# Token-by-token first norm, half groups at other units, later modulation groups and side loads moved

### What does this kernel compute?

```python
mod = (silu(c) @ ada_w + ada_b)          # [2048] -> 9 vectors of 2048, per sequence (9 sequences)
sh1, sc1, gt1, sh2, sc2, gt2, sh3, sc3, gt3 = mod
h = rmsnorm(x, g1) * (1 + sc1) + sh1
x = x + 0.5 * gt1 * swiglu(h, f1g, f1u, f1d)      # d_ff 5504
h = rmsnorm(x, g2) * (1 + sc2) + sh2
...                                               # w_in, RG-LRU heads, windowed attention, w_out
x = x + gt2 * (concat(lru_out, attn_out) @ w_out)
h = rmsnorm(x, g3) * (1 + sc3) + sh3
x = x + 0.5 * gt3 * swiglu(h, f2g, f2u, f2d)
y = rmsnorm(x, final)                             # outputs: y, conv, lru and key/value states
```

### What does the change do?

1. The first norm: ACT squares x as it came (tokens on partitions) with a sum along the row, takes Ln and Exp of the three sums per partition; DVE multiplies the identity by them, and PE spreads them over the partitions with three matmuls of `ones`. The 16 squares and the 16 sums on POOL over the turned x go away, and `turn_x` stands once behind each of 14 mod units and not twice behind each of 8.
2. In the passes and the first down units, the halves of the two groups stand in front of units 2, 4, 5 and 6 (counted from 0) and not of 0, 2, 4 and 6; units 0 and 1 run before group 2. Groups 10 and 11 are in the first eight down units; group 12 and all later ones move one place on, two into the tail, none into the last down.
3. POOL's side loads (sinks, tables, cached keys and values, gates, copies of the cache) no longer start together after 13 groups but one after another after 14, 16, 18, 20, 22 and 24 groups.
4. POOL prepares the first sample tokens with the norm first and scale and shift behind it. The identity is loaded first.

```diff
-SUM_AT = MODS + 1
-SET_UP = 2
+TURN_AT = 2
+HALF_AT = {2: (0, 0), 4: (0, 4), 5: (1, 0), 6: (1, 4)}
+SET_UP = 3
...
                 if with_mod:
                     with sp.Fori(1, 4) as c:
-                        chunk(u0, c * 12, c, c * 6 + 7, True, True)
-                    u = tail(u0 + 4 * CH_U)
-                    with sp.Fori(0, 4) as i:
-                        up_pair(u, i * 2, 4 * CB * P + i * (2 * P), i + 31)
+                        chunk(u0, c * 12, c, c * 6 + 6, True, True)
+                    u = tail(u0 + 4 * CH_U, 30)
+                    with sp.Fori(0, 3) as i:
+                        up_pair(u, i * 2, 4 * CB * P + i * (2 * P), i + 32)
...
-            for u in range(4):
+            for u in range(48):
+                if u % 8 in HALF_AT and u < 40:
+                    odd, first = HALF_AT[u % 8]
+                    head_group(u // 8 * 2 + 2 + odd, range(first, first + 4))
+                if u in (44, 46):
+                    head_group(12, range((u - 44) * 2, (u - 44) * 2 + 4))
                 head_unit(u)
-            head_group(2, range(MODS))
...
+            def spread_rstd():
+                pe.wait_ge(diag_ready, 1)
+                for t in range(3):
+                    n = P if t < 2 else SAMP
+                    last = mm(psum[:, 5, t * P:t * P + n], ones[0:n, :], diag[0:n, t, 0:n], start=True, stop=True)
+                last.then_inc(rstd_spread, 1)
+
             pe.wait_ge(x_in, 3 * 16)
+            for k in range(TURN_AT):
+                turn_x(k)
+            pe.wait_ge(c_ready, 1)
             for u in range(FIRST):
-                if u < MODS:
-                    turn_x(2 * u)
-                    turn_x(2 * u + 1)
-                if u == 0:
-                    pe.wait_ge(c_ready, 1)
                 mod_unit(u % MODS, u // MODS)
-                if u == MODS - 1:
+                if u + TURN_AT < KB:
+                    turn_x(u + TURN_AT)
+                if u == MODS - 2:
                     turn_parameters()
+                if u == MODS:
                     pe.wait_ge(prm_ready, 1)
                     mod_turn(0)
-                if u == SUM_AT:
-                    sum_of_squares(0)
+                if u == MODS + 1:
+                    spread_rstd()
             mod_turn(1)
...
             for q in range(QUARTERS):
-                first, second = 2 * q + 2, 2 * q + 3
                 for i in range(8):
-                    if i % 2 == 0:
-                        for n in range(4):
-                            mod_unit(i % 4 * 2 + n, first if i < 4 else second)
+                    if i in HALF_AT:
+                        half_group(i, 2 * q + 2)
                     quarter_unit(q, i)
-                    if i == 2:
-                        mod_turn(first)
-                    if i == 6:
-                        mod_turn(second)
...
-            for k in range(KB):
-                square(k, 0, dve_freed, k + 1)
+            act.wait_ge(x_in, 3 * 16)
+            squares = h_hi[:, :, :].rearrange("p k n -> p (k n)")
+            more = h_lo[:, :, :].rearrange("p k n -> p (k n)")
+            for t in range(2):
+                run(squares[:, t * D:(t + 1) * D], x_tok[:, t, :], ACT.Square, accum_out=ssq[:, t:t + 1])
+            chain(run(more[0:SAMP, 0:D], x_tok[0:SAMP, 2, :], ACT.Square, accum_out=ssq[0:SAMP, 2:3]))
+            chain(run(ssq, ssq, ACT.Ln, bias=eps, scale=1.0 / D))
+            run(ssq, ssq, ACT.Exp, scale=-0.5).then_inc(tok_rstd, 1)
             copy_group(0)
+            act.wait_ge(rstd_spread, 1)
+            run(rstd, psum[:, 5, 0:T], ACT.Copy).then_inc(rstd_ready, 1)
             split(0)
...
-            add_squares(0)
-            samples(0, 1, 0)
-
-            pool.wait_ge(mod_used, 13 * MODS)
+            first_samples()
+
+            pool.wait_ge(mod_used, 14 * MODS)
             pool.dma_start(sinks, io['attn_sinks'].broadcast_to((P, NH))).then_inc(sinks_in, 16)
             pool.dma_start(tables, io['tables']).then_inc(tables_in, 16)
+            pool.wait_ge(mod_used, 16 * MODS)
             load_cached_keys(0)
+            pool.wait_ge(mod_used, 18 * MODS)
             load_cached_values(0)
+            pool.wait_ge(mod_used, 20 * MODS)
             load_gates(0)
-            for new, old in (('k_sample', 'cache_k_win'), ('v_sample', 'cache_v_win')):
+            for n, (new, old) in enumerate((('k_sample', 'cache_k_win'), ('v_sample', 'cache_v_win'))):
+                pool.wait_ge(mod_used, (22 + 2 * n) * MODS)
                 pool.dma_start(io[new][0, :, 0:WIN - DS].rearrange("b s h d -> b (s h d)"),
                                io[old][0, :, DS:WIN].rearrange("b s h d -> b (s h d)")).then_inc(cache_stored, 16)
```

More of the change, by code:

```diff
@@ L197, in build @@
         sq, at = carve(at, 2, T)
+        diag = work[:, at - 2 * T - T:at - 2 * T - T + 3 * P].rearrange("p (t n) -> p t n", n=P)
         mod_raw_2, ffn_end = carve(at, MODS // 2, UNIT)
@@ L260, in build @@
         sink_pick = small[:, 74:78]
+        ssq = small[:, 42:45]
         eps = small[:, 78:79]
@@ L396, in chunk, with tail @@
                         down_eight(u, turns + i * 2, c * CB, i * (CB * P), group + 4 + i if mod_down else None)
-                def tail(u):
+                def tail(u, group):
                     for s in range(TAIL):
@@ L402, in tail @@
                             u += 1
+                            if group is not None and s > 0:
+                                mod_load((s - 1) * 4 + n, group + 1, group + 1)
                     for n in range(KB // 2):
@@ L405, in tail @@
                         u += 1
+                        if group is not None and n >= 4:
+                            mod_load(2 * n - 8, group + 2, group + 2)
+                            mod_load(2 * n - 7, group + 2, group + 2)
                     return u
@@ L442, in _ @@
             head_group(1, range(MODS))
-            for u in range(4):
-                head_unit(u)
-            head_group(2, range(MODS))
[L446 to L458, removed]
+            for u in range(48):
[4 more added lines that the diff above has]
+                    head_group(12, range((u - 44) * 2, (u - 44) * 2 + 4))
+                head_unit(u)
             ffn(U_F1, io['ffn1_w_gate'][0], io['ffn1_w_up'][0], io['ffn1_w_down'][0], True)
@@ L563, in sum_of_squares, with half_group @@
             def sum_of_squares(n):
-                pe.wait_ge(summed, n * KB + KB)
+                pe.wait_ge(summed, n * KB)
                 mm(psum[:, B_NORM, 0:T], ones, sum_sq, start=True, stop=True).then_inc(ms_ready, 1)
+            def spread_rstd():
[4 more added lines that the diff above has]
+                last.then_inc(rstd_spread, 1)
             pe.wait_ge(x_in, 3 * 16)
+            for k in range(TURN_AT):
+                turn_x(k)
+            pe.wait_ge(c_ready, 1)
             for u in range(FIRST):
-                if u < MODS:
-                    turn_x(2 * u)
-                    turn_x(2 * u + 1)
-                if u == 0:
-                    pe.wait_ge(c_ready, 1)
                 mod_unit(u % MODS, u // MODS)
-                if u == MODS - 1:
+                if u + TURN_AT < KB:
+                    turn_x(u + TURN_AT)
+                if u == MODS - 2:
                     turn_parameters()
+                if u == MODS:
                     pe.wait_ge(prm_ready, 1)
                     mod_turn(0)
-                if u == SUM_AT:
-                    sum_of_squares(0)
+                if u == MODS + 1:
+                    spread_rstd()
             mod_turn(1)
+            def half_group(i, group):
+                odd, part = HALF_AT[i]
+                for n in range(4):
+                    mod_unit(part + n, group + odd)
             def quarter_unit(q, i):
@@ L594, in quarter_unit @@
                         last = products(bank(g + m), u, j, 2 * P, m * P, h_hi[:, k, :], h_lo[:, k, :], j == 0, j == Q - 1)
+                    if j == 1 and i in (4, 6):
+                        mod_turn(2 * q + i // 2)
                 last.then_inc(unit_done, 1)
             for q in range(QUARTERS):
-                first, second = 2 * q + 2, 2 * q + 3
                 for i in range(8):
-                    if i % 2 == 0:
-                        for n in range(4):
-                            mod_unit(i % 4 * 2 + n, first if i < 4 else second)
+                    if i in HALF_AT:
+                        half_group(i, 2 * q + 2)
                     quarter_unit(q, i)
-                    if i == 2:
-                        mod_turn(first)
-                    if i == 6:
-                        mod_turn(second)
             def project(u, turns, g, gturns, h0, freed_before=0):
@@ L672, in chunk, with down_with_groups @@
                     return u + KB, g + KB
[L674 to L680, removed]
+                def down_with_groups(u, g, group):
+                    for n in range(KB):
+                        if n in HALF_AT:
```

(123 more changed lines are left out.)

32 lines of the change are left out of this document (10 added, 22 removed).

### Where does the old version spend its time?

How to read it: one execution, slowest core, us unless ns; L and a number is a source line. 1 busy time by engine, 2 the same in 40 slices (tenths; PEclk the granted TensorE clock), 3 DMA queues, 4 the chain that set the end, 5 groups by cost and what they waited for, 6 DMA issues and landing times.

```text
span 2437.8 us, 45806 instructions
## 1 busy us (share of the span) xinstructions
PE 2368.3 (97%) x17250; PEld 2263.0 (93%) x17250; DVE 1205.5 (49%) x2072; ACT 878.0 (36%) x1175; POOL 167.2 (7%) x195
## 2 busy tenths in 40 slices
PE   7999899999999999998999897999999999999998
PEld 3888899999999999997999897999999999999997
DVE  3565334434533454357676646354454454455444
ACT  3232222222222232234566634333333333333234
POOL 3000000000000000022031212000000000000002
PEclk9999999999999999999999998999999999999999
DMA  9999988888889858863443453554554554554552
GB/s 321 356 332 348 309 250 255 257 258 255 258 266 275 266 148 251 253 186 110 139 138 114 122 151 94 153 155 138 153 156 138 152 155 140 150 155 144 151 152 86
DMA packets 688437, 480.89 MB, mean 197 GB/s; under 512 B 15349, under 2 KB 611977, under 8 KB 687993
## 3 DMA queue, kind: packets, MB, share of 16 engines
q1 hardware_dynamic: 686416, 473.36, 64.8%
q0 software_dynamic: 1776, 6.26, 0.8%
q10 hardware_dynamic: 162, 0.14, 0.0%
HBM read 476.53 MB, written 5.13 MB: 198 GB/s over the span
## 4 chain that ended last, share of the span: by engine, by line
PE 90%; DVE 4%; ACT 2%; DMA 2%; issue 1%; POOL 0%; SPq 0%; DVEq 0%; POOLq 0%; ACTq 0%
PE ps L519 28%; PE ps L521 27%; PE ps L520 27%; PE ps L530 5%; PE ps L505 1%; DVE lo L1237 1%; DMA raw<-in_ffn_w_gate 1%; DMA mod_raw<-in_ada_w 1%; DVE h_lo L1283 1%; DVE work L1272 0%; ACT hi L917 0%; DVE work L1524 0%; DVE work L1570 0%; DVE work L1526 0%; PE ps L565 0%
## 5 line engine op out<-in xcount | busy, mean ns | idle before, releaser
L519 PE MATMUL ps<-h_hi,hi 128*128 128x320 f32 x3456 | 1083.5, 314 | 31.8 <-DVE lo L1237 15.2
L520 PE MATMUL ps<-h_lo,hi 128*128 128x320 f32 x3456 | 1072.8, 310 | 0.0
L521 PE MATMUL ps<-h_hi,lo 128*128 128x320 f32 x3456 | 1072.8, 310 | 0.0
L1237 DVE TENSOR_TENSOR lo<-raw,hi 128x1024 fp32r<-128x1024 f32 (+1 forms) x608 | 730.8, 1220 | 496.2 <-ACT hi L917 493.3
L917 ACT ACTIVATE hi<-raw 128x1024 fp32r<-128x1024 f32 (+1 forms) x608 | 623.8, 1049 | 943.4 <-PE ps L521 843.1
L519 PEld LDWEIGHTS ps<-h_hi,hi 128*128 128x128 f32 x3456 | 653.5, 189 | 52.0 <-issue 29.9
L520 PEld LDWEIGHTS ps<-h_lo,hi 128*128 128x128 f32 x3456 | 653.8, 189 | 0.7
L521 PEld LDWEIGHTS ps<-h_hi,lo 128*128 128x128 f32 x3456 | 653.4, 189 | 0.0
L519 PE MATMUL ps<-a_hi,hi 128*128 128x320 f32 x1376 | 426.8, 310 | 1.3 <-DVE a_lo L1391 1.3
L521 PE MATMUL ps<-a_hi,lo 128*128 128x320 f32 x1376 | 425.2, 309 | 0.0
L520 PE MATMUL ps<-a_lo,hi 128*128 128x320 f32 x1376 | 425.1, 309 | 0.0
(11 more groups left out here) (206 smaller groups left out, 913.0 us busy)
## 6 DMA issues: line engine op xcount, KB each, us to landing
raw<-in_ffn_w_gate SPq DMA_DIRECT2D x172, 512.0 KB, 4.1
raw<-in_ffn_w_up SPq DMA_DIRECT2D x172, 512.0 KB, 5.1
raw<-in_ffn_w_down SPq DMA_DIRECT2D x160, 512.0 KB, 4.8
mod_raw<-in_ada_w SPq DMA_DIRECT2D x144, 512.0 KB, 8.0
work<-in_ada_w SPq DMA_DIRECT2D x144, 512.0 KB, 8.2
raw<-in_w_in SPq DMA_DIRECT2D x56, 512.0 KB, 3.8
raw<-in_w_out SPq DMA_DIRECT2D x32, 512.0 KB, 3.9
raw<-in_ffn_w_down SPq DMA_DIRECT2D x16, 384.0 KB, 3.0
```

Of the source, the lines that this page charges most:

```text
L519: mm(out, w_hi, r_hi, start=first, stop=False)
L520: mm(out, w_hi, r_lo, start=False, stop=False)
L521: return mm(out, w_lo, r_hi, start=False, stop=last)
L1237: v.tensor_tensor(lo_slot(u)[:, 0:n], raw_slot(u)[:, 0:n], hi_slot(u)[:, 0:n], ALU.subtract).then_inc(lo_done, 1)
```

### How fast was the old version?

| what | value |
|---|---|
| median of 3 | 2438.03 us (2436.48 to 2438.07) |
| the profiled execution | 2439.62 us, span 2437.8 us |
| PE busy | 2368.3 us (97%) |
| PEld (weight load, beside PE) | 2263.0 us (93%) |
| DVE, ACT, POOL busy | 1205.5, 878.0, 167.2 us |
| granted TensorE clock, mean | 0.987 |
| HBM read | 476.53 MB |

### What was expected?

PE was taken to set the end, busy from 60 us except where data is missing. 2438 - 11 (side loads) + 1.5 (opening) + 1 (DMA) = 2429.5, stated as 2428 us since the opening could do better; range 2419 to 2436.

### Did it help?

Change in run time: +2.2%.

| | before | after |
|---|---|---|
| median | 2438.05 us | 2491.45 us |
| ratio | | 1.022 (95% interval 1.0204 to 1.0236) |
| span of the profiled execution | 2437.8 us | 2491.4 us |
| granted clock, mean | 0.987 | 0.980 |
| PE busy | 2368.3 us | 2381.2 us |

The kernel became 53 us slower, not 10 us faster. Nearly all of it is lost ahead of 300 us. The first SiLU behind the first chunk starts at 347.6 us and at 298.1 us before: 49.5 us later, although one group of 8 mod units (two half groups of 1.93 us, 3.9 us) has been left for later. From there to the end the loss grows by 4.1 us, about the price of that group.

A forecast was written before the change was run, and what follows sets the result against it.

The forecast's parts named there:

- the 12.6 us lost at 260 to 320 us: At POOL's side loads: PE loses 12.6 us, 9.0 of them idle, the rest clock at 0.91; spreading the loads gains 11.
- six more mod units between transposes: Opening: six more units at 0.54 us each add 3.2 us; group 1 done near 47 us, not 44.7.
- a path of about 5 us: Opening, behind group 1: path to first product shortens from 7.6 to about 5 us; first product at about 52 us as before.
- the opening costs 1 to 2 us net: Opening: half a group, 1.9 us, now comes behind the first product; net cost 1 to 2 us, summed as 1.5.
- the moved halves keep PE's work: Passes: moved groups and moved halves leave PE's work unchanged.
- three half groups in a row cost 1 us of DMA: Passes, in front of units 4, 5 and 6: more asked of already full DMA at once; 1 us allowed.
- The strongest way to the other side: Lumped half groups starve PE some 3 us each pass, clock falls, stall at 262 us only moves on: 2441 us.

### Why was the prediction wrong?

The measured outcome, 53 us slower (2438.05 to 2491.45 us), has one main cause: the new place of the half groups' loads in SyncE's single order of issues. With nothing changed but the place of these loads, each half group issued four units later, the changed kernel took 2435.4 us, 56 us less, and PE's waits between 60 and 330 us fell from 48.3 to 5.8 us.

The mechanism is a chain through three engines that each work in a fixed order. A half group has only its own slots, and they come free when PE has used the same half of the group before. The change put the load of the odd group's second half directly in front of that of unit 6, while its slots come free only in front of unit 4. ACT and DVE, however, split unit 6 behind unit 2, four units ahead of PE. So both stood until a load had come that could not even be issued yet: ACT waited 113.3 us for weights between 60 and 300 us, against 29.4 us before, 22.4 of these at the side loads. Behind the late split stood what PE needs at once, DVE's sums, which free banks, and ACT's copy of the group, for which PE stood up to 9.9 us in the middle of unit 4. PE's waits there came to 48.3 us where one of 9.0 us had been. The DMA share fell from 1.02 to 0.78 between 60 and 300 us and the granted clock from 0.98 to 0.89. Moving this one half group's loads behind units 6 and 7 gave back 33.8 of the 53.4 us (2457.7 us). It is the lateness of these splits at the moment when PE needs what follows them that costs, not ACT's waiting as such: in that kernel ACT still waited 101.3 us for weights, but PE's waits had fallen to some 20 us.

The Trainium skill, "Perfetto Trace Analysis", Tensor Engine Instruction, says that ACT, DVE and GpSimd are strict FIFO. The traces agree: the 0.37 us copy, ready to run since PE's mod units ended near 73.4 us, began only at 84.45 us, behind two splits.

The rival, that the copy and the turn in the middle of a unit were badly placed and the loads harmless, fell. With the copy two units earlier and the loads left alone, PE no longer waited for it, and the kernel still took 2474.4 us; PE then waited 23.4 us for sums. The early copy is worth some 17 us there (one run); with the loads four units later PE did not wait for the copy at all, though it stood in its late place.

Point by point:

- That the 12.6 us lost at 260 to 320 us come from the side loads, and that 11 of them are gained: right. With only the side loads spread, the kernel took 2425.75 us, 11.8 us less, with PE busy in all of 250 to 300 us at clock 1.00. When they started together, weight loads that had landed after 7.5 to 8.9 us in the stretch before took 21.4 us.
- That six more mod units between transposes put off the end of group 1 from 44.7 to about 47 us, that a path of about 5 us leads from there to the first product, at about 52 us, and that the opening costs 1 to 2 us net: close in size, but in part by luck. Group 1 was copied at 47.78 us, the path took 5.3 us, the first product came at 53.04 us. The reason given, 1.01 us for a mod unit between transposes against 0.47 us in a row, does not hold: it compares two levels of the clock. At the slow level two mod units in a row took 1.91 us, 0.95 us each; at the fast level one between transposes took 0.57 us (last section). The kernel before ran the last six units of group 1 at the fast level and the changed one ran them all at the slow level, six times about 0.5 us, which is the 3.1 us by which the group came later. With the passes put back, and opening, moved groups and spread loads kept, the kernel took 2429.9 us, 4.2 us more than with the spread loads alone, a rough figure, as the intervals overlap.
- That the moved halves keep PE's work, and that three half groups in a row cost 1 us of DMA: this is the step that failed, by some 60 us (2491.45 against 2429.9 us with the passes put back). The order of the loads is 56 us of it; the other 5.5 us go with the new places of the halves in PE's order, and no run says which part of them. It asked whether the DMA engines could carry the bytes, and they could: they were idle more than a fifth of the time. It did not ask when each load may be issued, nor how far ahead of PE its consumer stands.
- The strongest way to the other side, a PE starved for some 3 us in each pass, 2441 us: the right place and direction, but told as the DMA engines being asked for more at once than they carry, and four times too small: the 61.5 us between 2491.45 and 2429.9 us, over four passes and the first down units, are some 12 us each.

With the passes as they were before the change, their load order included, the prediction's sum would have come out: 2428 us forecast, 2429.9 us measured. With the load order alone mended it is 2435.4 us, just inside the range of 2419 to 2436 us.

### What carries over to other kernels?

Where one engine issues all loads in one order, write beside each load the event that lets it be issued and the point at which the first engine, not PE, wants what stands behind it. Here a load whose slots PE freed two units ahead of using them again stood in front of data that is split four units ahead, and it cost tens of us. A DMA share that fell from 1.02 to 0.78 while ACT waited for weights spoke of the order of issues and of slots, not of bandwidth. Side loads, in turn, left PE without a stall where the DMA share was 0.86 to 0.93, and cost 11.8 us where they started together while the engines were full.

When two rows give the cost of one instruction in two surroundings, see first that both ran at the same level of the clock, by the duration of a like instruction near each.

### What did the runs show of the hardware?

In the opening PE ran slow though the column of the granted clock read 1.00. In the profiled execution after, a mod unit of 8 matmuls took 1.08 us and a transposed block 0.99 us up to 45 us. In that of the kernel with the loads four units later, the same instructions dropped to 0.64 us from 19.97 us on (the kernel after first, then that one):

```profile
21.97 0.99 PE L506 MATMUL ps<-ident,work 128*128 128x128 f32 x3
22.89 1.08 PE L531 MATMUL ps<-work,c_t 128*32 128x256 f32 x8
```

```profile
21.68 0.64 PE L507 MATMUL ps<-ident,work 128*128 128x128 f32 x3
22.25 0.64 PE L532 MATMUL ps<-work,c_t 128*32 128x256 f32 x8
```

The durations look like TensorE's two clock levels, 1.2 and 2.4 GHz, and this opening like one that can run at either. The Trainium skill, "TensorE: Matmul & The Clock Gate", What's actually happening, says that the default state is throttled and that activity releases it; the slow openings agree with it, the column does not.

The kernel before changed level within its opening, also at a column of 1.00: two mod units in a row (16 matmuls) took 1.94 us at 38.74 us and 1.07 us at 41.79 us, and the four behind them 1.91 us:

```profile
41.79 1.07 PE L530 MATMUL ps<-mod_raw,c_t 128*32 128x256 f32 x16
...
42.67 1.91 PE L530 MATMUL ps<-work,c_t 128*32 128x256 f32 x32
```

So its group 1 ended 3.1 us ahead of that of the changed kernel, which stayed at the slow level to 47 us. Why one opening rises and another does not, the runs do not show: the changed opening was profiled in six kernels and rose in one.

With the fast opening the first product came at 44.91 us, 8 us earlier, and was slow again (0.47 us a matmul, clock 0.50) after PE had stood for 4.8 us. Whether this makes the spread of that kernel's runs, 2430.3 to 2442.2 us, is open: only one execution of it was profiled.
